# One running block loop for the eight experts: gather, output split and scatter moved into neighbouring blocks

### What does this kernel compute?

```python
logits = (xf @ router_w)
top_val, top_idx = lax.top_k(logits, 2)
gates = jax.nn.softmax(top_val, axis=-1)
...
def swiglu(h, w_gu, w_down):
    g, u = jnp.split(h @ w_gu, 2, axis=-1)
    return (jax.nn.silu(g) * u) @ w_down
...
ys = swiglu(rows of expert e, w_gu[e], w_down[e])      # 1024 -> 2 x 3584 -> 1024
out[row_tok] += ys * gate
```

### What was edited?

The outer loop no longer has a block of its own at its start. One pass over an expert is now seven blocks, each with a gate_up, a down and an act_T:

- the *first block* has gate_up of block 1 and down of block 0, with the two halves of the last expert's scatter, one ahead of down and one behind it, both through banks 6 and 7; the transposes of `pick` follow, and `start=True` stands in its first down products, and the two products with zeros are gone;
- four *plain blocks* in an inner loop;
- the *gather block*, with the gather between gate_up of block 6 and down of block 5;
- a plain block with gate_up of block 0 of the *next* expert and down of block 6 of this one.

Only expert 0's block 0 stands ahead of the loop. The eighth expert is written out behind it: it has no gather, and its last down (`last_down`) does the left half of the columns over both tiles first, and the output split of that half waits for it alone (`m_half`). `passes` became `again` (0 or 1). SyncE's list has the same tiles in the same order of use. At the very end, ScalarE and VectorE have the split of the following square's first tile ahead of `upper_T` and `lower_T`, where it was behind them.

SyncE and ScalarE:

```diff
+            def inner_blocks(r0, e):
+                with sp.Fori(0, N_MB - 1) as j:
+                    expert_gu(T_MOE + 4, r0 + j, e, j + 1)
+                    expert_down(T_MOE + 8, r0 + j, e, j)
+
             def experts(first):
-                with sp.Fori(0, N_EXP) as e:
+                with sp.Fori(0, N_EXP - 1) as e:
                     r0 = e * N_MB + first * N_MB
-                    expert_gu(T_MOE, r0, e, 0)
-                    with sp.Fori(1, N_MB) as b:
-                        r = r0 + b - 1
-                        expert_gu(T_MOE + 4, r, e, b)
-                        expert_down(T_MOE + 8, r, e, b - 1)
-                    expert_down(T_MOE + 4, r0 + (N_MB - 1), e, N_MB - 1)
-
+                    inner_blocks(r0, e)
+                    expert_gu(T_MOE + 4, r0 + (N_MB - 1), e + 1, 0)
+                    expert_down(T_MOE + 8, r0 + (N_MB - 1), e, N_MB - 1)
+                with sp.Fori(N_EXP - 1, N_EXP) as e:
+                    inner_blocks(e * N_MB + first * N_MB, e)
+
+            with sp.Fori(0, 1) as e:
+                expert_gu(T_MOE, e, e, 0)
...
+            def first_block(n, g):
+
+                split_hi(act, T_MOE + 6, g)
+                upper_T(g + 1)
+                act.wait_ge(tile_used, nth(T_MOE + 3, g))
                 for half in range(2):
-                    nc.scalar.activation(y_hi[:, 512 * half:512 * half + 512], ps[:, 4 + half, :],
-                                         ACT.Copy).then_inc(m_yhi, 1)
+                    expert_out_hi(half)
+                split_hi(act, T_MOE + 7, g)
+                gate_of(T_MOE + 5, g)
+                for c in range(8, 12):
+                    split_hi(act, T_MOE + c, g)
...
+            def gather_block(n, g, more):
+
+                split_hi(act, T_MOE + 6, g)
+                upper_T(g + 1)
+                act.wait_ge(m_pickT, n + 1)
+                nc.scalar.activation(pickT[:, :], ps[:, 3, 0:SEQ], ACT.Copy).then_inc(m_pickT_copied, 1)
+                split_hi(act, T_MOE + 7, g)
+                gate_of(T_MOE + 5, g)
+                for c in range(8, 11):
+                    split_hi(act, T_MOE + c, g)
+                if more:
+                    expert_rows_hi(n + 1)
+                split_hi(act, T_MOE + 11, g)
...
+            g_end = again * (N_EXP * N_MB) + N_EXP * N_MB
+            split_hi(act, T_MOE + 0, g_end)
+            upper_T(g_end)
+            act.wait_ge(m_half, 1)
+            expert_out_hi(0)
+            act.wait_ge(tile_used, nth(T_MOE - 1, g_end))
+            expert_out_hi(1)
+            split_hi(act, T_MOE + 1, g_end)
+            split_hi(act, T_MOE + 2, g_end)
```

VectorE:

```diff
+            def add_rows(n, t):
+
+                dve.wait_ge(m_scattered, n * 2 + (t + 1))
+                nc.vector.scalar_tensor_tensor(
+                    out=h[:, t, :], in0=ps[:, 6:8, :].rearrange("p b n -> p (b n)"),
+                    scalar=e_gate[:, t, bass.ds(n, 1)], in1=h[:, t, :], op0=ALU.mult,
+                    op1=ALU.add).then_inc(m_added, 1)
...
+            def first_block(n, g):
+
+                split_lo(dve, T_MOE + 6, g)
+                lower_T(g + 1)
+                expert_out_lo(n)
+                for c in range(7, 10):
+                    split_lo(dve, T_MOE + c, g)
+                add_rows(n, 0)
+                split_lo(dve, T_MOE + 10, g)
+                mult(g + 2, T_MOE + 7, g)
+                split_lo(dve, T_MOE + 11, g)
+                add_rows(n, 1)
...
+            def gather_block(n, g, more):
+
+                split_lo(dve, T_MOE + 6, g)
+                lower_T(g + 1)
+                if more:
                     dve.wait_ge(m_pickT, n + 1)
                     picks(n + 1)
-                    with dve.Fori(1, N_MB) as b:
-                        r = r0 + b - 1
-                        split_lo(dve, T_MOE + 6, r)
-                        lower_T(r0 + b)
-                        for c in range(7, 11):
-                            split_lo(dve, T_MOE + c, r)
-                        mult(r0 + b + 1, T_MOE + 7, r)
-                        split_lo(dve, T_MOE + 11, r)
-                    r1 = r0 + N_MB
-                    lower_T(r1)
-                    split_lo(dve, T_MOE + 0, r1)
+                for c in range(7, 11):
+                    split_lo(dve, T_MOE + c, g)
+                mult(g + 2, T_MOE + 7, g)
+                if more:
                     expert_rows_lo(n + 1)
-                    split_lo(dve, T_MOE + 1, r1)
-                    expert_out_lo(n)
+                split_lo(dve, T_MOE + 11, g)
...
+            g_end = again * (N_EXP * N_MB) + N_EXP * N_MB
+            split_lo(dve, T_MOE + 0, g_end)
+            lower_T(g_end)
+            expert_out_lo(again * N_EXP + N_EXP)
...
                 ins.then_inc(m_added, 1)
+            split_lo(dve, T_MOE + 1, g_end)
             for half in range(2):
                 norm_lo(5, 1, V_PLE, half)
```

TensorE, first what goes, then what comes:

```diff
-                    gate_up(T_MOE, r0, r0, n)
-                    scatter(n)
-                    for t in range(TT):
-                        ins = transpose(ps[:, 3, t * P:(t + 1) * P], pick[:, t, :])
-                    ins.then_inc(m_pickT, 1)
-                    act_T(r0)
-                    pe.wait_ge(m_added, n * 2 + 1)
-                    for m in range(2):
-                        nc.tensor.matmul(ps[:, 4 + m, :], xe_hi[:, 0, :], zeros[:, :], start=True, stop=False)
-                    with pe.Fori(1, N_MB) as b:
-                        r = r0 + b - 1
-                        gate_up(T_MOE + 4, r, r0 + b)
-                        down(T_MOE + 8, r, r, False)
-                        act_T(r0 + b)
-                    pe.wait_ge(m_added, n * 2 + 2)
-                    gather(n + 1)
-                    down(T_MOE + 4, r0 + (N_MB - 1), r0 + (N_MB - 1), True)
-            last_scatter(passes * N_EXP)
...
+            def scatter(n, t):
+
+                if t:
+                    pe.wait_ge(m_added, n * 2 + 1)
+                else:
+                    pe.wait_ge(m_pickT_copied, n + 1)
+                    pe.wait_ge(m_ylo, n * 2 + 2)
                 for m in range(2):
                     cols = slice(512 * m, 512 * m + 512)
-                    pe.wait_ge(m_yhi, n * 2 + m)
+                    nc.tensor.matmul(ps[:, 6 + m, :], pickT[:, t * P:(t + 1) * P], y_hi[:, cols],
+                                     start=True, stop=False)
+                    ins = nc.tensor.matmul(ps[:, 6 + m, :], pickT[:, t * P:(t + 1) * P], y_lo[:, cols],
+                                           start=False, stop=True)
+                ins.then_inc(m_scattered, 1)
...
+            def last_down(c, r, m):
+
+                pe.wait_ge(m_lo, m + 2)
+                tiles = [[w.rearrange("p (k m n) -> p k m n", k=2, m=2) for w in tile(c + half, r)] for half in range(2)]
+                for s in range(2):
+                    for half in range(2):
+                        wh, wl = tiles[half]
+                        for kk in range(2):
+                            k = 2 * half + kk
+                            ins = products(ps[:, 4 + s, :], ff_hi[:, k * P:(k + 1) * P], ff_lo[:, k * P:(k + 1) * P],
+                                           wh[:, kk, s, :], wl[:, kk, s, :], False, k == 3)
+                        if s:
+                            ins.then_inc(tile_used, 1)
+                    if s == 0:
+                        ins.then_inc(m_half, 1)
+
+            def first_block(n, g):
+
+                gate_up(T_MOE + 4, g, g + 1)
+                scatter(n, 0)
+                down(T_MOE + 8, g, g, start=True)
+                scatter(n, 1)
+                for t in range(TT):
+                    ins = transpose(ps[:, 3, t * P:(t + 1) * P], pick[:, t, :])
+                ins.then_inc(m_pickT, 1)
+                act_T(g + 1)
+
+            def plain_blocks(g0):
...
+            gate_up(T_MOE, 0, 0, 0)
+            act_T(0)
+            with pe.Fori(0, again * N_EXP + (N_EXP - 1)) as n:
+                g0 = n * N_MB
+                first_block(n, g0)
+                plain_blocks(g0)
+                g = g0 + (N_MB - 2)
+                gate_up(T_MOE + 4, g, g + 1)
+                pe.wait_ge(m_added, n * 2 + 2)
+                gather(n + 1)
+                down(T_MOE + 8, g, g)
+                act_T(g + 1)
```

More of the change, by code:

```diff
@@ L177, in build @@
         slot_of = sb("slot_of", [TT, 1 + 2 * N_EXP])
[L178 removed]
+        again_t = sb("again_t", [1], I32)
         pickT = sb("pickT", [SEQ], F32R)
@@ new lines, in _ @@
+            with dve.Fori(0, again * N_EXP + (N_EXP - 1)) as n:
+                g0 = n * N_MB
+                first_block(n, g0)
+                with dve.Fori(1, N_MB - 2) as j:
+                    plain_block(g0 + j)
+                gather_block(n, g0 + (N_MB - 2), True)
+                plain_block(g0 + (N_MB - 1))
+            n = again * N_EXP + (N_EXP - 1)
+            g0 = again * (N_EXP * N_MB) + (N_EXP - 1) * N_MB
+            first_block(n, g0)
+            with dve.Fori(1, N_MB - 2) as j:
```

(28 more changed lines are left out.)

241 lines of the change are left out of this document (115 added, 126 removed).

### Where does the old version spend its time?

The page is one execution under the profiler, slowest core; times in us unless marked ns, Lnnn a source line. Parts: engine busy times, 40 slices in busy tenths (PEclk is TensorE's granted clock), DMA queues, the critical chain, the costliest instruction groups (busy, mean ns, idle before and its releaser), DMA issues.

```text
span 1571.1 us, 19860 instructions
## 1 busy us (share of the span) xinstructions
PE 1517.6 (97%) x6937; PEld 1236.9 (79%) x6937; DVE 1209.0 (77%) x985; ACT 1028.8 (65%) x932; POOL 13.3 (1%) x25
## 2 busy tenths in 40 slices
PE   7989999999988999999999999999999999999997
PEld 6877888877877888788788788878878878887875
DVE  5886444467777888888788788788888878878885
ACT  6656444465757677677677677767767767776774
POOL 3000000000000000000000000000000000000000
PEclk9989999999899999999999999999999999999998
DMA  9515655545334999999799899999989989998970
GB/s 342 186 57 182 190 183 191 181 154 174 136 100 164 341 366 335 317 369 366 271 372 367 294 345 364 330 321 357 371 283 363 364 289 354 372 317 322 372 266 27
DMA packets 198642, 434.21 MB, mean 276 GB/s; under 512 B 7571, under 2 KB 32345, under 8 KB 198617
## 3 DMA queue, kind: packets, MB, share of 16 engines
q1 hardware_dynamic: 197224, 431.13, 77.7%
q0 software_dynamic: 1248, 2.69, 0.5%
q10 hardware_dynamic: 144, 0.07, 0.0%
HBM read 432.80 MB, written 1.05 MB: 276 GB/s over the span
## 4 chain that ended last, share of the span: by engine, by line
PE 90%; ACT 4%; DVE 4%; issue 1%; DMA 0%; DVEq 0%; ACTq 0%; SPq 0%
PE ps L310 27%; PE ps L311 27%; PE ps L312 27%; PE ps L1275 3%; PE ps L1625 2%; ACT w_hi L295 2%; DVE w_lo L301 1%; PE ps L1406 1%; DVE h L1193 1%; ACT L295 1%; PE ps L1637 0%; PE ps L1639 0%; PE ps L1704 0%; PE ps L1411 0%; DMA h<-x_d 0%
## 5 line engine op out<-in xcount | busy, mean ns | idle before, releaser
L301 DVE TENSOR_TENSOR w_lo<-raw,w_hi 128x2048 fp32r<-128x2048 f32 (+1 forms) x411 | 935.6, 2282 | 257.3 <-ACT w_hi L295 257.3
L295 ACT ACTIVATE w_hi<-raw 128x2048 fp32r<-128x2048 f32 (+1 forms) x411 | 782.6, 1908 | 304.5 <-PE ps L312 302.6
L310 PE MATMUL ps<-w_hi,x_hi 128*128 128x512 f32 (+1 forms) x1184 | 475.1, 401 | 9.5 <-DVE w_lo L301 4.9
L311 PE MATMUL ps<-w_lo,x_hi 128*128 128x512 f32 (+1 forms) x1184 | 465.6, 393 | 0.0
L312 PE MATMUL ps<-w_hi,x_lo 128*128 128x512 f32 (+1 forms) x1184 | 464.8, 393 | 0.0
L310 PEld LDWEIGHTS ps<-w_hi,x_hi 128*128 128x128 f32 x1184 | 226.5, 191 | 61.8 <-DVE w_lo L301 6.1
L312 PEld LDWEIGHTS ps<-w_hi,x_lo 128*128 128x128 f32 x1184 | 225.8, 191 | 50.1
L311 PEld LDWEIGHTS ps<-w_lo,x_hi 128*128 128x128 f32 x1184 | 226.6, 191 | 45.4
L310 PE MATMUL ps<-w_hi,ff_hi 128*128 128x512 f32 x536 | 213.0, 397 | 1.4 <-DVE ff_lo L1095 1.4
L311 PE MATMUL ps<-w_lo,ff_hi 128*128 128x512 f32 x536 | 212.4, 396 | 0.0
L312 PE MATMUL ps<-w_hi,ff_lo 128*128 128x512 f32 x536 | 212.4, 396 | 0.0
(11 more groups left out here) (239 smaller groups left out, 869.2 us busy)
## 6 DMA issues: line engine op xcount, KB each, us to landing
raw<-moe_w_gu_d SPq DMA_DIRECT2D x224, 1024.0 KB, 5.3
raw<-moe_w_down_d SPq DMA_DIRECT2D x112, 1024.0 KB, 5.1
raw<-ffn_w_gu_d SPq DMA_DIRECT2D x44, 512.0 KB, 4.6
raw<-w_in_d SPq DMA_DIRECT2D x20, 1024.0 KB, 6.4
raw<-ffn_w_down_d SPq DMA_DIRECT2D x10, 1024.0 KB, 4.8
raw<-w_out_d SPq DMA_DIRECT2D x8, 1024.0 KB, 5.2
raw<-ple_w_gate_d SPq DMA_DIRECT2D x8, 1024.0 KB, 5.1
raw<-w_in_d SPq DMA_DIRECT2D x4, 544.0 KB, 9.3
```

The costliest lines, as they stand in the source:

```text
L295: nc.scalar.activation(w_hi[:, c % SPLIT, 0:w], raw[:, c % RING, 0:w], ACT.Copy).then_inc(hi_ready, 1)
L301: nc.vector.tensor_tensor(w_lo[:, c % SPLIT, 0:w], raw[:, c % RING, 0:w], w_hi[:, c % SPLIT, 0:w].bitcast(F32), ALU.subtract).then_inc(lo_ ...
L310: nc.tensor.matmul(acc, xh, wh, start=start, stop=False)
L311: nc.tensor.matmul(acc, xh, wl, start=False, stop=False)
```

### What were the times without the change?

| | before |
|---|---|
| median of three runs | 1573.7 us (1571.61 to 1575.22) |
| profiled execution, span from first to last instruction | 1571.1 us |
| TensorE busy | 1517.6 us, 97% |
| VectorE busy | 1209.0 us, 77% |
| ScalarE busy | 1028.8 us, 65% |
| read from HBM | 432.80 MB, mean 276 GB/s |

### What did the forecast say?

The prediction took TensorE, with 90% of the chain of waits, as the bound. Its terms summed to -31.8 us, taking the span from 1571.1 to 1539.3; with 2.6 carried over to the median, 1542 us, range 1537 to 1552.

### Faster or slower?

Faster: a run takes 1.7% less time than it did.

| | before | after |
|---|---|---|
| median, four runs each | 1572.65 us (1570.26 to 1575.22) | 1544.6 us (1544.53 to 1547.43) |
| ratio | 1 | 0.9826, 95% interval 0.9812 to 0.9840 |
| profiled execution, span | 1571.1 us | 1542.7 us |

What follows compares the result with a forecast made beforehand.

Steps and rivals of the forecast that it cites:

- The boundary: -32.6: Seven boundaries between experts: each expert takes 124.95 us instead of 129.61, seven times 4.66 saved, -32.6 us.
- expert 0 (-1.0): Between expert 0's gate_up and the next block: 3.4 us in place of 4.4, -1.0 us.
- tile 7 (+0.3): First block: tile 7's split stays 0.3 us ahead of its use; +0.3 us taken in all.
- the one on the table loads: In the experts: 15 of 16 table loads go, off TensorE's path except through 0.5 us; no term of their own.
- about 0.5, a wait for a weight tile: At each boundary, ahead of the scatter: a wait for a weight tile, about 0.5 us of the boundary's cost.
- The wait ahead of last_down: End of the experts: TensorE stands 4.5 us ahead of last_down, against the dropped gather's 3.57; net +0.9 us.
- The clock at the end: last_down starts at 1.2 GHz after TensorE's standstill: +1.4 us, from 0 to 3.4.
- From the end of down to the square: Stretch from last_down's end to the square: 8.0 us instead of 8.8, -0.75 us, between -2 and +1.
- Transfers: Rival: weight transfers set the pace, each expert stays at 338 GB/s, 130.3 us; about 1574 us; chance 0.04.
- Late tiles: Rival: late tiles in first or gather block, TensorE waits up to 2.29 us an expert; 1558 us; chance 0.12.
- Tile 8: Rival: tile 8 comes late in all 56 blocks through slower ScalarE or VectorE; 1609 us; chance 0.04.
- A worse end: Rival: two half-clock stretches and a slow scatter at the end, +4, 1546 us; chance 0.80 together with the forecast.

Runs made afterwards that it cites:

- before_one_load: Kernel before with one silu of a single column ahead of the expert loop, leaving one table load there instead of two a pass; 1552.10 us.
- tail_order: Kernel after with the split of the square's tile 0 behind upper_T and lower_T again; 1543.14 us.
- tail_fill: Kernel after with 18 unused products ahead of last_down; 1541.79 us.
- tail_all: tail_order plus norm_hi ahead of the split of tile 2 and half of norm_lo ahead of the split of tile 1; 1536.17 us.
- tail_all_fill: tail_all with 6 unused products ahead of last_down and 3 ahead of the square; 1535.43 us.
- after_less_dma: Kernel after loading only half the columns of each down weight tile, engine instructions unchanged; 1547.86 us.
- after_delay7: Kernel after with a memset of 1024 columns on VectorE ahead of tile 7's split in each first block; 1549.24 us.
- before_fill: Kernel before with six unused products at each boundary while TensorE waits for the multiplication; 1565.22 us.
- after_two_loads: Kernel after with two table loads a pass again, by one exp of a single column ahead of silu in the first block; 1549.87 us.
- before_peel: Kernel before with the inner loop's first pass written out, no products with zeros, the row-addition wait behind gate_up; 1555.97 us.

### Why was the prediction right in its total, and where it was wrong?

**The boundary: -32.6, right.** 124.95 forecast, 125.03 measured. From the terms, the last act_T should end at 506.6 + 1.3 + 7 x 124.95 + 6 x 17.04 + 2.1 + 0.3 = 1487.2; it ends at 1487.17. So the terms of expert 0 (-1.0) and of tile 7 (+0.3) together came out as well, with some luck in the last tenths: TensorE was done with expert 0's gate_up at 506.1 and not 506.6, the seven boundaries took 7 x 0.08 more, and no wait for tile 7 is in the list. The total did not depend on knowing the cause: it was the rhythm with boundaries less the rhythm without.

**The causes inside it: wrong.** The step that failed is the one on the table loads: "They are not on TensorE's path except through the 0.5 us above: no term of their own." They delay ScalarE's splits, those VectorE's, those the multiplication, and act_T waits for that, 1.3 us a boundary; that wait, with the one for the row addition, takes the clock down at five of seven boundaries. 19.5 of the 28 us go with the loads alone. The prediction read the wait of 2.1 us as "for VectorE's multiplication" and stopped there. The row to go on with was in view: the chain has the table load at 754.10, 11 us ahead of the multiplication. I judged it by that distance, not by what queues behind it. The Trainium skill, "ScalarE: Activation LUTs", section "What ACT_TABLE_LOAD costs", has 1283 ns for the load itself and 1380 more for a drain. The rows agree with the first (1283 in every one) and show no drain: the load begins at 625.61, right as the copy ahead of it ends at 623.67 + 1.92, and the next copy begins at 626.90, right behind the load.

The other piece named there, "about 0.5, a wait for a weight tile", was right in size: 0.20 of waiting, and 0.27 by which the first product behind it is longer. That the loads cause it, as the sentence on the loads has it, before_one_load shows. The wait for the row addition, 0.54, has its place.

**The wait ahead of last_down: right.** 4.5 forecast, 4.7 in the list of waits; last_down starts at 1491.84, and 1487.2 + 4.5 is 1491.7. tail_order shows that it comes from the order of the two splits: 1.9 is left.

**The clock at the end: mis-sized.** +1.4 forecast for last_down, within 0 to 3.4. Measured are ten slow products in last_down, 10 x 0.20 = 2.0 (tail_fill gets 15.87 - 13.78 = 2.1 back), and some 13 in the square, 2.7: from its start to the end it takes 35.0 us, before 1571.1 - 1538.78 = 32.3. Together 4.7, where even the upper bound, written for last_down alone, was 3.4. (Two stretches of its own 1.4 would have made 2.8.) The forecast priced the clock behind the gap it had found and not behind the next. It did put the split of tile 1 ahead of norm_lo in that place, and counted the 2.29 us as a delay; that the same split makes TensorE's pause 2.76 instead of 0.90, and that the clock falls behind this one, was not followed up. The difference of 3.3 is nearly all that separates the span forecast (1539.3) from the measured one (1542.7). tail_fill takes the part of last_down and some of the square's away, tail_all the square's, tail_all_fill both.

**From the end of down to the square: right.** -0.75, to 8.0 us; measured 1507.71 - 1499.81 = 7.9. tail_all has 1506.32 - 1500.22 = 6.1 there, so 1.8 of these went with the split of tile 1 in front of norm_lo, and with it the changed order on ScalarE.

**The rivals.** *Transfers*: after moves 353 GB/s over 977 us, and with 292 (after_less_dma) it is no faster. The Trainium skill, "DMA: Bandwidth & Descriptors", section "Bandwidth", has 341 GB/s for transfers of 1 MB issued from GpSimd. Here SyncE issues them, several are under way at once, and they moved 353: for these the trace does not agree. *Late tiles*: none. The margin was 0.47 where 0.3 was worked out, and after_delay7 shows that a delay of 1.07 breaks it by 0.6. *Tile 8*: a block kept its length (act_T at 615.07 and 632.13, 17.06), with no wait. *A worse end* came about, through the clock, with 3.3 of its 4 us.

The median lies 1.9 above the profiled span, where 2.6 was carried over; that hid 0.7 of the miss.

### What carries over to other kernels?

A wait "for VectorE's multiplication" is not a cause: follow it back through the lists of VectorE and ScalarE until something stands there that the work does not need, whatever its distance from the wait. Here that was two table loads a pass, and one activation of one column ahead of the loop is worth 19.5 us. Try the small edits that remove such a thing before a rewriting: the two smallest gave the time of the whole change. And behind every standstill of TensorE that a change makes or lengthens, price the next products at 1.2 GHz, or give it unused products to do.

### What did the runs show of the hardware?

- Adding work made the kernel faster: six unused products in each boundary gave 6.3 us (before_fill), 18 at the end 2.8 by the medians and 3.2 by the cuts (tail_fill).
- A wait costs more than its length. The first product behind one took 0.50 or 0.51 us where the next took 0.23, at full clock: behind 0.20 us at 759.68 (before), 0.41 at 646.25 (after_two_loads) and 0.66 at 638.05 (after_delay7).
- The granted clock falls with a delay. In tail_order, behind a wait of 1.9 us, three products ran at full speed (0.50, 0.23, 0.23) and only then came those of 0.43. A look at the first product alone would have missed it.
- One standstill of 1.4 us in a boundary left the clock alone at all seven (before_peel), and so did one of 0.54 us (before_one_load). The two, one a little behind the other, took it down at five of seven, and left it alone at the other two with the same waits (before). Ahead of the square a last pause of 0.90 (before) and 0.95 us (tail_all) kept it, one of 2.76 (after) did not. Where between these the change comes, and what the work ahead of a pause does to it, these runs don't settle.
- What a delay of one engine costs depends on what queues behind it: two loads of 1.28 us a pass cost 19.5 us in the kernel before and 5.3, at another place of ScalarE's list, in the kernel after.
